# Second attention of a two-block transformer: value products with the values stationary as column tiles, and a turn back

### What does this kernel compute?

```python
# neighbourhood attention: heads 0 to 7; latent attention: heads 8 to 15
p = softmax(q @ k.T * scale (+ bias and mask))          # per head, 256 x 256
o = p @ v                                               # per head, 256 x 64
mixed = concat([rms_norm(o_na, na_out_norm_g),
                rms_norm(o_mla, mla_out_norm_g)], -1) @ w_out
```

### Which lines change?

The values become stationary (128 keys x 64 columns), and the turned probabilities stream, 256 queries at a time. Two heads lie side by side as column tiles: the even head's output goes to partitions 0 to 63 and the odd head's to 64 to 127, so that queries lie along the free axis. ScalarE copies a bank of four heads' outputs to SBUF, TensorE turns it back as four 128 x 128 tiles (`back0` to `back3`), and VectorE divides by the sums while it reads the turned bank. `pt2` has four buffers in place of two, and the turns of `ona`, their splits and the squares of the first attention's norm move to other heads. The order in `X` changes with them.

```diff
-MQK_AT, ONA_AT = 4, (12, 15)
+MQK_AT = 4
...
+NA_BACK_AT, ONA_AT, MLA_BACK_AT = {8: 0, 9: 1}, {13: 0, 15: 1}, {14: 0}
...
-           + [use for n in range(16) for use in ((f"probs{n}", 1), (f"mqk{n - MQK_AT}", 2 * (0 <= n - MQK_AT < 4)),
-                                                  (f"ona{ONA_AT.index(n)}" if n in ONA_AT else f"none{n}", n in ONA_AT))]
-           + [("omla", 2), ("h4", 4), ("f3", 1), ("rf3", 1)])
+           + [use for n in range(16)
+              for use in ((f"probs{n}", 1), (f"mqk{n - MQK_AT}", 2 * (0 <= n - MQK_AT < 4)),
+                          (f"back{NA_BACK_AT.get(n, f'_{n}')}", n in NA_BACK_AT),
+                          (f"ona{ONA_AT.get(n, f'_{n}')}", n in ONA_AT),
+                          (f"back{MLA_BACK_AT.get(n, -n) + 2 if n in MLA_BACK_AT else f'__{n}'}", n in MLA_BACK_AT))]
+           + [("back3", 1), ("omla", 2), ("h4", 4), ("f3", 1), ("rf3", 1)])
...
     nqk = place("nqk", [P, 8, T], F32)
+    c_at = top[0]
     c_hi = place("c_hi", [P, 3, T], F32R)
...
     pt2 = place("pt2", [P, 2, W], F32)
+    pt2_c = nc.alloc_sbuf_tensor_at("pt2_c", [P, 2, W], F32, offset=c_at)
+    oT = nqk[:, :, :].rearrange("p (j k) t -> p j (k t)", j=4)
     assert top[0] <= below, (top[0], below)
...
+    def probs_T2(n):
...
+        return (pt2, pt2_c)[n // 2 % 2][:, n % 2, :]
...
     def two(bank, parts=P):
...
             feed(S["ukv"], 1)
...
+            def copy_values(j):
+                act.wait_ge(pv2, 2 * j + 2)
+                b = (G["na"], G["mla"])[j // 2] % 2 * 2 + j % 2
+                act.activation(oT[:, j, :], acc[b][:, :], ACT.Copy).then_inc(acc_drained[b], 1)
...
             for n in range(16):
...
                                    scale=MLA_SCALE).then_inc(tp_free[x % 2], 1)
-                if n == 10:
+                if n in (7, 9):
+                    copy_values(n // 9)
+                if n == 12:
+                    for j in range(2):
+                        wait_tp_free(act, X[f"back{j}"])
                     for m in range(MT):
-                        wait_drained(act, G["na"], m)
                         square("na", 0, m, o2[:, 0, m, :])
-                if n in (13, 15):
-                    k = n // 15
+                if n == 14:
+                    copy_values(2)
+                for k in {15: (0, 1)}.get(n, ()):
                     split(X[f"ona{k}"], (2 * k, 2 * k + 1), par[:, PAR["na_g"]:PAR["na_g"] + 4], xt1_hi)
...
                     feed(S["out2"] + n - 4, 1)
+            copy_values(3)
+            for j in range(2, 4):
+                wait_tp_free(act, X[f"back{j}"])
             for m in range(MT):
-                wait_drained(act, G["mla"], m)
                 square("mla", 0, m, o2[:, 1, m, :])
...
-            def values(n):
-                g = G["na"] if n < 8 else G["mla"]
-                if n % 8 == 0:
-                    for m in range(MT):
-                        wait_bank(pe, g, m)
-                wait_tp_free(pe, X[f"probs{n}"])
-                hd = n % 8
-                for m in range(MT):
-                    for kt in range(2):
-                        v = u2[:, kt, 1024 + HD * hd:1024 + HD * hd + HD] if n < 8 else mv[:, kt, hd, :]
-                        mm = pe.matmul(acc[g % 2 * 2 + m][:, HD * hd:HD * hd + HD],
-                                       pt2[:, n % 2, (2 * m + kt) * P:(2 * m + kt + 1) * P], v,
+            def values_pair(t):
+                g = G["na"] if t < 4 else G["mla"]
+                if t % 4 == 0:
+                    for j in range(2):
+                        wait_bank(pe, g, j)
+                for n in (2 * t, 2 * t + 1):
+                    wait_tp_free(pe, X[f"probs{n}"])
+                o = acc[g % 2 * 2 + t % 4 // 2][:, t % 2 * T:(t % 2 + 1) * T].rearrange("p (m q) -> p m q", m=MT)
+                for kt in range(2):
+                    for side in range(2):
+                        n = 2 * t + side
+                        v = u2[:, kt, 1024 + HD * n:1024 + HD * n + HD] if n < 8 else mv[:, kt, n - 8, :]
+                        mm = pe.matmul(o[HD * side:HD * side + HD], v,
+                                       probs_T2(n).rearrange("p (m k q) -> p m k q", m=MT, k=2)[:, :, kt, :],
                                        start=kt == 0, stop=kt == 1)
-                    if m == 0 and hd == 7:
-                        mm.then_inc(acc0_full[g % 2], 1)
+                        if (t % 4, kt, side) == (3, 1, 0):
+                            mm.then_inc(acc0_full[g % 2], 1)
                 mm.then_inc(pv2, 1)
...
+            def turn_back(j):
+                wait_drained(pe, (G["na"], G["mla"])[j // 2], j % 2)
+                turn(X[f"back{j}"], [(m * T + pair * P, oT[:, j, pair * T + m * P:pair * T + (m + 1) * P])
+                                     for m in range(MT) for pair in range(2)])
...
-            for n in range(15):
+            for n in range(16):
                 if n >= 2:
...
                     turn_latent_heads(0, 1, mk)
-                if n >= 1:
-                    values(n - 1)
+                if n >= 2 and n % 2 == 0:
+                    values_pair(n // 2 - 1)
                 if n > MQK_AT:
                     turn_latent_heads(n - MQK_AT, 1, mk)
-                if n == ONA_AT[0]:
-                    turn_ona(0)
-            values(14)
-            turn_probs(15)
-            turn_ona(1)
+                if n in NA_BACK_AT:
+                    turn_back(NA_BACK_AT[n])
+                if n in ONA_AT:
+                    turn_ona(ONA_AT[n])
+                if n in MLA_BACK_AT:
+                    turn_back(2 + MLA_BACK_AT[n])
+            values_pair(7)
...
                     if (c, q) == (0, 0):
-                        values(15)
+                        turn_back(3)
                     if (c, q) == (1, 0):
...
                                       ALU.mult).then_inc(acc_drained[b], 1)
-            def drain_values2(which, g):
...
-                dve.wait_ge(pv2, 8 * which + 8)
-                dve.reciprocal(inv2[:, which], sum2[:, which]).then_inc(inv2_done, 1)
-                dve.wait_ge(inv2_done, which + 1)
-                for m in range(MT):
-                    b = g % 2 * 2 + m
-                    dve.tensor_tensor(o2[:, which, m, :].rearrange("p (a d) -> p a d", d=HD),
-                                      acc[b][:, :].rearrange("p (a d) -> p a d", d=HD),
-                                      inv2[:, which, m, :].unsqueeze(2).to_broadcast([P, 8, HD]),
-                                      ALU.mult).then_inc(acc_drained[b], 1)
+            def drain_values2(j):
...
+                x, heads = X[f"back{j}"], slice(4 * (j % 2), 4 * (j % 2) + 4)
+                dve.wait_ge(pv2, 2 * j + 2)
+                dve.reciprocal(inv2[:, j // 2, :, heads], sum2[:, j // 2, :, heads]).then_inc(inv2_done, 1)
+                dve.wait_ge(inv2_done, j + 1)
+                wait_tp_full(dve, x)
+                dve.tensor_tensor(o2[:, j // 2, :, j % 2 * T:(j % 2 + 1) * T].rearrange("p m (a d) -> p m a d", d=HD),
+                                  tp[x % 2][:, :].rearrange("p (m a d) -> p m a d", m=MT, d=HD),
+                                  inv2[:, j // 2, :, heads].unsqueeze(3).to_broadcast([P, MT, 4, HD]),
+                                  ALU.mult).then_inc(tp_free[x % 2], 1)
...
                 wait_tp_full(dve, x)
-                if n >= 2:
-                    dve.wait_ge(pv2, n - 1)
-                dve.tensor_copy(pt2[:, n % 2, :], tp[x % 2][:, :]).then_inc(tp_free[x % 2], 1)
-                if n in (13, 15):
-                    k = n // 15
+                if n >= 4:
+                    dve.wait_ge(pv2, n // 2 - 1)
+                dve.tensor_copy(probs_T2(n), tp[x % 2][:, :]).then_inc(tp_free[x % 2], 1)
+                for k in {14: (0,), 15: (1,)}.get(n, ()):
                     split(X[f"ona{k}"], (2 * k, 2 * k + 1), pcol("na_g", 4), xt1_hi, xt1_lo, HI["ona"] + 2 * k)
...
                     dve.tensor_copy(mkT[:, 2 * k:2 * k + 2, :], two(tp[x % 2], 96)).then_inc(tp_free[x % 2], 1)
-                if n == 8:
-                    drain_values2(0, G["na"])
-                if n == 10:
+                if n in NA_BACK_AT:
+                    drain_values2(NA_BACK_AT[n])
+                if n == 11:
                     mean_square("na")
-                if n == 11:
+                if n == 12:
                     scale_values("na", 0, na_scaled)
+                if n in MLA_BACK_AT:
+                    drain_values2(2 + MLA_BACK_AT[n])
             for c in range(2):
...
                 head2(n)
-            drain_values2(1, G["mla"])
+            drain_values2(3)
             mean_square("mla")
...
```

### Where does the old version spend its time?

One profiled execution on the slowest core, in us unless ns is written; L12 is line 12 of the kernel. 1 busy time (PEld: TensorE's weight loads), 2 busy tenths in 40 slices (PEclk: granted clock), 3 DMA queues, 4 the chain that ended last, 5 costly groups with the idle time before them and its releaser, 6 DMA issues.

```text
span 929.6 us, 16744 instructions
## 1 busy us (share of the span) xinstructions
PE 921.1 (99%) x6268; PEld 835.9 (90%) x6268; DVE 596.3 (64%) x849; ACT 490.6 (53%) x765; POOL 302.2 (33%) x140
## 2 busy tenths in 40 slices
PE   9999999999999999999999999999999999999997
PEld 8999877788899999888999998888889889999886
DVE  6968977756657777633766665457476866666523
ACT  6788467644454444444644444447355654445441
POOL 0000000000135455544245556554441044445442
PEclk9999999999999999999999999999999999999999
DMA  8756675455556667796566666655513356666661
GB/s 261 245 182 190 194 235 164 127 168 190 165 166 191 196 198 234 243 245 191 181 193 191 188 195 193 220 156 164 171 61 98 113 152 189 194 199 192 188 201 66
DMA packets 132797, 169.49 MB, mean 182 GB/s; under 512 B 16731, under 2 KB 88446, under 8 KB 132614
## 3 DMA queue, kind: packets, MB, share of 16 engines
q1 hardware_dynamic: 132582, 168.67, 58.9%
q10 hardware_dynamic: 160, 0.07, 0.0%
HBM read 167.61 MB, written 1.10 MB: 181 GB/s over the span
## 4 chain that ended last, share of the span: by engine, by line
PE 92%; DVE 3%; issue 1%; ACT 1%; DMA 1%; POOL 1%; SPq 1%; DVEq 0%; POOLq 0%; ACTq 0%
PE acc L904 14%; PE acc L962 14%; PE acc L906 14%; PE acc L905 14%; PE acc L964 14%; PE acc L966 14%; PE tp L980 3%; PE acc L1315 1%; DVE w_lo L1400 1%; DMA w_raw<-in_w_ffn_out 1%; PE sc L1270 1%; PE sc L1116 1%; PE tp L1135 1%; PE acc L1048 1%; POOL w_lo L2068 1%
## 5 line engine op out<-in xcount | busy, mean ns | idle before, releaser
L541 ACT ACTIVATE w_hi<-w_raw 128x1024 fp32r<-128x1024 f32 x300 | 316.7, 1058 | 280.2 <-PE acc L906 129.7
L2068 POOL TENSOR_TENSOR w_lo<-w_raw,w_hi 128x1024 fp32r<-128x1024 f32 x106 | 277.0, 2614 | 515.7 <-ACT w_hi L541 515.7
L1400 DVE TENSOR_TENSOR w_lo<-w_raw,w_hi 128x1024 fp32r<-128x1024 f32 x194 | 255.3, 1320 | 203.5 <-ACT w_hi L541 203.0
L962 PE MATMUL acc<-xt_hi,w_hi 128*128 128x256 f32 x1248 | 347.8, 279 | 0.1
L966 PE MATMUL acc<-xt_hi,w_lo 128*128 128x256 f32 x1248 | 346.8, 278 | 0.0
L964 PE MATMUL acc<-xt_lo,w_hi 128*128 128x256 f32 x1248 | 346.8, 278 | 0.0
L962 PEld LDWEIGHTS acc<-xt_hi,w_hi 128*128 128x128 f32 x1248 | 234.5, 188 | 1.4 <-issue 0.9
L966 PEld LDWEIGHTS acc<-xt_hi,w_lo 128*128 128x128 f32 x1248 | 235.7, 189 | 0.0
L964 PEld LDWEIGHTS acc<-xt_lo,w_hi 128*128 128x128 f32 x1248 | 234.4, 188 | 0.1
L904 PE MATMUL acc<-w_hi,hid_hi 128*128 128x512 f32 x264 | 103.1, 391 | 0.2 <-DVE w_lo L1400 0.2
L906 PE MATMUL acc<-w_lo,hid_hi 128*128 128x512 f32 x264 | 102.8, 389 | 0.0
(11 more groups left out here) (228 smaller groups left out, 948.9 us busy)
## 6 DMA issues: line engine op xcount, KB each, us to landing
w_raw<-in_ffn_w_gu SPq DMA_DIRECT2D x172, 256.0 KB
w_raw<-in_w_in SPq DMA_DIRECT2D x68, 512.0 KB
w_raw<-in_w_ffn_in SPq DMA_DIRECT2D x88, 256.0 KB
w_raw<-in_ffn_w_down SPq DMA_DIRECT2D x44, 512.0 KB
w_raw<-in_w_ffn_out SPq DMA_DIRECT2D x22, 512.0 KB
w_raw<-in_w_rnn_out SPq DMA_DIRECT2D x8, 512.0 KB
w_raw<-in_w_attn_out SPq DMA_DIRECT2D x8, 512.0 KB
w_raw<-in_w_o SPq DMA_DIRECT2D x8, 512.0 KB
```

Source lines behind the costliest of these rows:

```text
L541: act.activation(w_hi(q), w_raw[:, b, :], ACT.Copy).then_inc(hi_done[b], 1)
L962: pe.matmul(o, w_hi(s + q)[:, cols], xt1_hi[:, k, :], start=q == 0 and c == 2 * b and j == 0, stop=False, skip_group_check=True)
L1400: dve.tensor_tensor(w_lo(q), w_raw[:, b, :], w_hi(q).bitcast(F32), ALU.subtract).then_inc(lo_done[b], 1)
L2068: pool.tensor_tensor(w_lo(q), w_raw[:, b, :], w_hi(q).bitcast(F32), ALU.subtract).then_inc(lo_done[b], 1)
```

### How fast was the old version?

| what | before |
|---|---|
| time, median of 3 runs | 927.36 us (927.27 to 927.52) |
| profiled execution, its own time | 931.35 us |
| its span | 929.6 us |
| granted clock of TensorE, mean share of full speed | 0.998 |
| TensorE busy (PE) | 921.1 us, 99% of the span |
| VectorE / ScalarE / GpSimd busy | 596.3 / 490.6 / 302.2 us |

### What was expected?

TensorE was taken to bound the stage, busy nearly throughout. From 927.4 us: value products -5.0, turns back +1.8, waits at first heads +0.6 and at the end +1.7 give 926.5 us, between 923.6 and 930.2.

### What happened to the run time?

New time over old: 1.0033, so close to no change.

The changed kernel takes 930.48 us (median of 10 runs, 929.85 to 933.93) against 927.65 us before (median of 10): a ratio of 1.0033, 95% interval 1.0023 to 1.0044. It is slower by about 3 us; 926.5 us were forecast, in a range of 923.6 to 930.2.

The account below looks back on a forecast made before the run.

Parts of the forecast that it names:

- Value products as column tiles: Second attention, per pair of heads: overlapping tiles take 1.06 us instead of 1.68 us, saving 0.62 us, 5.0 us for eight.
- Turns back: Second attention, TensorE: four turns of the copied outputs at 0.45 us each add 1.8 us.
- TensorE's own work in all: Second attention: 5.0 us saved on value products less 1.8 us for turns back leaves 3.2 us.
- Waits of the first heads: Around the first pairs: shorter value products move TensorE sooner to its wait for exponentials, costing about 0.6 us.
- Waits at the end: At `back2`: TensorE waits for ScalarE and VectorE on the bank of `ona0`, then division delays probabilities' copy; 1.7 us net.
- The strongest way to end slower: Value products: column tiles run one after another, 1.72 us a pair, nothing saved, about 931 us; slower overall given 0.23.

### Why was the prediction wrong?

The main cause of the slower kernel is waits. In the second attention, taken from its first scores by pairs to the turn of `omla` (the stage), TensorE waited 0.16 us before and 4.75 us after, 4.59 us more, while its own work there, the stage without its waits, shrank by only 2.45 us; the stage grew by 2.14 us, from 52.80 to 54.94 us. Taking two of the new waits down by edits elsewhere in the changed kernel (one ScalarE operation moved ahead of the last exponentials, four copies moved from VectorE to ScalarE) shortened the stage by 1.89 us and brought the ratio from 1.0033 to 1.0005 (0.9995 to 1.0014).

The forecast for the kernel, 926.5 us, was 0.9 us less than before: TensorE's own work was to fall by 3.2 us, and waits were to take 2.3 us of it back. The stage came out 2.14 us longer, 3.04 us apart. The terms, by what each measured:

- **Value products as column tiles, forecast 1.06 us a pair: right in kind, a little short in size.** The two tiles overlap: eight instructions took 1.01 us, where four untiled ones with the same 256 columns take 0.86 us. But the steps next to a pair became longer. From scores to the pair's first product it takes 0.96 us (701.65 to 702.61 in the trace after) where from scores to a turn it takes 0.86 us, and the turn behind it 0.49 us (703.63 to 704.12) where others take 0.43 us: about 0.15 us a pair. The forecast priced the pair alone and put these steps at nothing, though the trace of the kernel before had their like at the scores by pairs: the turn ahead of them takes 0.54 us (684.10 to 684.64) where others take 0.44 us, and the value products behind them 0.95 us (685.70 to 686.65) where others take 0.84 us. Two latent heads took 3.76 us of TensorE (701.22 to 704.98) against 2 x 2.15 = 4.30 us before, 0.54 us less, where 0.62 us was forecast.
- **Turns back, forecast 1.8 us: right.** Leaving them out, with the two waits already shortened, took 1.68 us off the stage.
- **TensorE's own work in all: 3.2 us less forecast, 2.45 us less measured.** This accounts for 0.75 us of the 3.04. Eight pairs at 0.08 us less than forecast make 0.64 us of it, an estimate from the two heads just named.
- **Waits of the first heads, forecast 0.6 us: mis-sized, 1.62 us measured** (0.63 + 1.15 us, less the 0.16 us of before). This is the largest miss, and the step that failed is a reading. The prediction took 0.69 us around the first pairs for a wait of TensorE, which shorter value products would lengthen by about 0.6 us, what one pair saves. The piece of 0.69 us in the chain of waits was ScalarE's work; TensorE's idle time there was 0.16 us, because it made value products meanwhile. What the chain said was that ScalarE, and VectorE behind it, were already as late as TensorE. Both engines keep the same times in the two traces: VectorE's maxima of head 2 start 7.48 us after the first scores (680.38 - 672.90 and 677.01 - 669.53), it then works with gaps of at most 0.13 us, eight copies of latent keys and values among its work, and ScalarE's exponentials of head 4, which wait for it, start at 14.21 us in both. Before, then after:

```profile
687.11 0.51 ACT L843 ACTIVATE sb<-sb,nm 128x256 f32<-128x256 f32 x1 [1.76 <-DVE nm L1942]
...
683.74 0.51 ACT L861 ACTIVATE sb<-sb,nm 128x256 f32<-128x256 f32 x1 [1.76 <-DVE nm L1975]
```

  So the turn of head 4 starts 15.35 us after the first scores in both kernels (688.25 - 672.90 and 684.88 - 669.53). Before, the value products of three heads were done by then; after, those of two, in less than half the time, because those of head 2 now come with those of head 3, behind that turn; the time that came free could only become a wait. With four of VectorE's copies given to ScalarE in the changed kernel, the turn of head 4 came at 13.88 us, and the two waits fell from 1.78 to 0.90 us.
- **Waits in the middle, not forecast: 0.78 us measured** (0.44 and 0.34 us). Before, a head's value products stood in every step between the turns; now they come with every second head. In steps without them the turns, which share two banks, follow each other, and the next one waits for VectorE's or ScalarE's copy of the bank. That the order causes it is read from the trace; no run undid it, so this cause is argued and not shown.
- **Waits at the end, forecast 1.7 us: the mechanism was right but for its last step, 2.19 us measured** (1.68 + 0.51 us). The rows of the changed kernel's timeline show it, ScalarE, VectorE and TensorE in order of time:

```profile
710.15 0.47 ACT L861 ACTIVATE sb<-sc,nm 128x256 f32<-128x256 f32 x1
710.50 0.20 ACT L861 ACTIVATION_READ_ACCUMULATOR sb<-sc,nm 128x1 f32 x1
710.60 0.84 ACT L575 ACTIVATE xt_hi<-tp,par 128x256 fp32r<-128x256 f32 x2
711.47 0.88 DVE L1453 SCALAR_TENSOR_TENSOR xt_lo<-tp,par,xt_hi 128x256 fp32r<-128x256 f32 x2 [0.94 <-ACT xt_hi L575]
712.49 0.63 PE L1004 MATMUL tp<-ident,nqk 128*128 128x128 f32 x4 [1.68 <-DVE xt_lo L1453]
713.22 0.69 DVE L2003 TENSOR_TENSOR o<-tp,inv 128x512 f32<-128x512 f32 x1 [0.77 <-PE tp L1004]
713.83 0.68 DVE L2021 COPY pt_c<-tp 128x512 f32<-128x512 f32 x1
714.06 0.63 PE L1004 MATMUL tp<-ident,o 128*128 128x128 f32 x4 [0.51 <-DVE o L2003]
714.66 1.08 PE L1341 MATMUL acc<-pt_c,mv 128*64 128x256 f32 x8
```

  ScalarE makes the high part of `ona0` after the last exponentials, VectorE the low part after that, and only then is the bank free for `back2`; the turn of `ona1` uses the same bank again and waits 0.51 us for the division of `back2` to read it. The forecast had the copy of the last probabilities, behind that division, as what TensorE waits for. That copy ends at 714.51 us, when the turn of `ona1` is still running, and delays the last value products by less than 0.1 us. `ona0` itself had been turned at 708.76 us. With the high part moved ahead of the last exponentials the wait ahead of `back2` fell from 1.68 to 0.64 us, and the stage by the same 1.04 us.

The terms add up to the miss: 0.75 + 1.02 + 0.78 + 0.49 = 3.04 us. The strongest way to end slower that was named, column tiles that run one after another, with about 931 us, has nearly the time that came, but not the cause: the tiles overlap. (By the forecast's own terms that case comes to 927.4 + 0.3 + 1.8 + 0.6 + 1.7 = 931.8 us.)

### What carries over to other kernels?

A faster step on the busiest engine is worth only what the other engines' chain leaves it: before such a change, compare when the next dependent instruction can start by the other engines, not only how long the engine itself is idle. A piece of another engine in the chain of waits isn't idle time of the busy one; where the two are level, all that is saved up to there turns into a wait. New steps that share a buffer with old ones (here `back2` and `ona0`) inherit the old one's last reader, so the order of that reader in its queue has to move with them.

### What did the runs show of the hardware?

Two heads' products as 128 x 64 column tiles overlapped like the scores as 64 x 128 row tiles: eight instructions of 256 columns in 1.01 us against 1.06 us. In the trace after, the eight begin two at a time, one for each tile and 0.01 us apart, and the later twos follow at 0.21 us, which is the distance of two untiled scores. The forecast left out the price next to them. The first weight load of a pair came after 0.33 us without one, and that of the turn behind it after 0.39 us:

```profile
702.61 0.63 PEld L1341 LDWEIGHTS acc<-pt,mv 128*64 128x64 f32 x8 [0.33 <-issue]
703.62 0.42 PEld L1004 LDWEIGHTS tp<-ident,sb 128*128 128x128 f32 x4 [0.39 <-issue]
```

Between untiled groups the loads run ahead of the products (the next scores: load at 704.01 us, first product at 704.12 us), and here they didn't (702.61 us for both at the pair); together it made about 0.15 us a pair. The Trainium skill (TensorEngine Tiling (Array Packing), Key Properties) says that a change of the tiling mode, not of the tile alone, drains TensorE. The trace agrees in that the loads don't run ahead at either switch; the 0.15 us is this trace's.
